# Attention items of 256 queries and two key tiles, in one unbroken chain over six attentions

**Trace summary.** How to read it: one execution, slowest core, us unless ns; L and a number is a source line. 1 busy time by engine, 2 the same in 40 slices (tenths; PEclk the granted TensorE clock), 3 DMA queues, 4 the chain that set the end, 5 groups by cost and what they waited for, 6 DMA issues and landing times.

```text
span 1069.4 us, 20858 instructions; the slowest of 8 cores (1061.1 to 1069.4 us)
## 1 busy us (share of the span) xinstructions
PE 876.0 (82%) x7932; PEld 427.3 (40%) x7932; DVE 545.8 (51%) x964; ACT 631.2 (59%) x792; POOL 349.7 (33%) x407
## 2 busy tenths in 40 slices
PE   2456479899699989989989678588879888999994
PEld 0243244444354444434433344333344345444441
DVE  0136536567545767543635144454237375575546
ACT  0142666667465555657666757765577876666662
POOL 0225524034024235413420144332154232532413
PEclk9988699999899989999999699898889989999998
DMA  9798800205500000320223169312123001110102
GB/s 210 223 241 183 216 12 2 80 2 44 57 21 1 21 11 21 109 90 11 73 84 97 41 116 193 63 38 91 1 47 65 1 2 41 41 60 2 53 27 99
DMA packets 41299, 74.54 MB, mean 70 GB/s; under 512 B 8880, under 2 KB 17328, under 8 KB 41200
## 3 DMA queue, kind: packets, MB, share of 16 engines
q1 hardware_dynamic: 27600, 53.12, 16.1%
q0 software_dynamic: 13600, 20.09, 12.7%
HBM read 79.90 MB, written 9.45 MB: 84 GB/s over the span
## 4 chain that ended last, share of the span: by engine, by line
PE 57%; DVE 13%; ACT 12%; issue 7%; DMA 5%; POOL 4%; SPq 1%; DVEq 0%; another core or an unknown queue 0%; ACTq 0%; POOLq 0%
PE pp L795 11%; PE pp L947 10%; PE pp L983 10%; PE pp L861 8%; ACT pt L1174 6%; PE pp L766 5%; PE pp L745 4%; DMA xb<-xs 3%; PE pp L704 3%; ACT junk L1044 2%; PE pp L681 2%; PE pp L661 1%; DVE R L1230 1%; ACT xn L1055 1%; DVE R L1299 1%
## 5 line engine op out<-in xcount | busy, mean ns | idle before, releaser
L1174 ACT ACTIVATE pt<-pp 128x1024 bf16<-128x1024 f32 x448 | 455.0, 1024 | 254.9 <-PE pp L947 238.6
L795 PE MATMUL pp<-xn,wi 128*128 128x512 bf16 x672 | 170.2, 387 | 1.6 <-DVE R L1407 0.6
L947 PE MATMUL pp<-qg,kv 64*128 64x512 bf16 x576 | 117.9, 406 | 44.3 <-ACT pt L1174 41.8
L983 PE MATMUL pp<-kv,pt 128*128 128x65 bf16 x2304 | 125.1, 199 | 8.1 <-DVE R L1530 4.5
L983 PEld LDWEIGHTS pp<-kv,pt 128*128 128x128 bf16 x2304 | 89.8, 100 | 78.3 <-issue 74.7
L1708 POOL TENSOR_TENSOR xb<-R,xb 128x512 f32<-128x512 f32 x60 | 76.1, 1275 | 89.8 <-DVE R L1444 88.2
L947 PEld LDWEIGHTS pp<-qg,kv 64*128 64x128 bf16 x576 | 27.9, 93 | 150.5 <-ACT pt L1174 89.5
L1628 POOL TENSOR_SCALAR ss<-ss 128x8 f32<-128x8 f32 x42 | 10.6, 252 | 220.0 <-DVE ss L1270 219.8
L795 PEld LDWEIGHTS pp<-xn,wi 128*128 128x128 bf16 x672 | 59.3, 99 | 57.2 <-issue 4.4
L1635 POOL TENSOR_TENSOR rs<-ss,half 128x8 f32<-128x8 f32 x42 | 70.8, 1686 | 9.0 <-POOL ss L1628 8.7
L1444 DVE TENSOR_TENSOR R<-pp,gbc 128x512 f32<-128x512 f32 x64 | 43.3, 687 | 52.3 <-PE pp L861 46.8
(11 more groups left out here) (193 smaller groups left out, 1292.6 us busy)
## 6 DMA issues: line engine op xcount, KB each, us to landing
wo<-w_ada SPq DMA_DIRECT2D x48, 256.0 KB, 5.3
qg<-w_ada SPq DMA_DIRECT2D x48, 256.0 KB, 4.1
xb<-xs SPq DMA_DIRECT2D x5, 2048.0 KB, 16.0
wi<-w_in POOLq DMA_DIRECT2D x2, 3072.0 KB, 33.9
wi<-w_in POOLq DMA_DIRECT2D x4, 1024.0 KB, 27.0
ys<-xb SPq DMA_DIRECT2D x8, 512.0 KB, 2.7
mixf<-rows POOLq DMA_DIRECT2D x14, 256.0 KB, 7.5
gbc<-gsc SPq DMA_DIRECT2D x6, 512.0 KB, 4.2
```

What stands on the lines that cost most here:

```text
L795: mm = first(e.matmul(banks[b], lhsT=wi[:, k, FEATS[name]:FEATS[name] + 128], rhs=xn_of(t)[:, k, :], start=(k == 0), stop=(k == 7)))
L947: mm = e.matmul(banks[st + ab], lhsT=KT[64 * ab:64 * ab + 64, kt * 128:(kt + 1) * 128], rhs=q[64 * ab:64 * ab + 64, j, :], start=True, sto ...
L983: mm = e.matmul(banks[4 + ab][:, 66 * i:66 * i + 65], lhsT=pt[:, idx % NPT, ab * 512 + i * 128:ab * 512 + (i + 1) * 128], rhs=V[:, vt, ab, ...
L1174: e.activation(out=pt[:, idx % NPT, :], in_=pp[:, st * 512:(st + 2) * 512], func=AF.Exp, scale=0.125)._wait_ge(*at("st", a, idx)).then_inc ...
```

**Timings so far.**

| what | value |
|---|---|
| time, median of 2 | 1081.26 us (1078.06 to 1084.47) |
| profiled execution, its own time / span | 1071.0 / 1069.4 us |
| spans of the 8 cores | 1061.1 to 1069.4 us |
| TensorE (PE) busy, share of span | 876.0 us, 82% |
| ScalarE (ACT) / VectorE (DVE) / GpSimd (POOL) busy | 631.2 / 545.8 / 349.7 us |
| the 448 exponentials (L1174), 128x1024 | 1024 ns each; from 124.3 to 1042.8 us |
| reciprocal, division, gating at a segment's end (L1527, L1530, L1538) | 203, 692, 751 ns |
| chain that ended last, by engine | PE 57%, DVE 13%, ACT 12%, issue 7%, DMA 5% |

**Computes.**

```python
def _attend(q, k, v):
...
        s = jnp.einsum('bqkgd,btkd->bkgqt', qblk, k).astype(jnp.float32) * scale
        p = jax.nn.softmax(s, axis=-1)
        return jnp.einsum('bkgqt,btkd->bqkgd', p.astype(v.dtype), v)
...
def _layer(x, mod, norm_g, w_in, q_g, k_g, conv_w, conv_b, pool_w, pool_scale, w_out,
           angs, ctx_k, ctx_v):
...
    xn = _rmsnorm(x, norm_g) * (1 + scl) + shift
    proj = xn @ w_in
...
    attn = _attend(q, k_all, v_all) * jax.nn.silu(z_a)
    conv = b_c * _short_conv(c_c * h_c, conv_w, conv_b) * jax.nn.silu(z_c)
    pool = _pool_mix(u_p, pool_w, pool_scale) * jax.nn.silu(z_p)
    out = jnp.concatenate([attn, conv, pool], axis=-1) @ w_out
    return x + gate * out, k, v
```

**Change tried.** An item becomes two key tiles for 256 queries (a half, `h`) of a pair of heads: four score matmuls of 256 columns and eight value matmuls of 65. There are 448 items as before, and 74 segments. Two items' scores are issued together in all attentions (banks 0 and 1, and 2 and 3); values go to bank 4 alone, and filler to banks 5, 6 and 7. The values of items g-2 and g-1 follow the scores of g and g+1, each with its filler behind it, and items are counted over all attentions, so nothing is drained between two of them. ScalarE does both exponentials of a pair and then the units of both. VectorE gates half as many queries at a time, and the two halves alternate in `att`, `R4` and `rcp`. The output products of rows 0 and 1 of the last group move from after the last attention into it. The products of the modulation (`MA`), when issued in an attention, no longer hold a bank between their two parts: a second VectorE instruction adds them. Shorter edits of the bookkeeping (buffer waits, gate vector loads) are left out here.

```diff
-LEAD, TAIL = 1, 1
+LEAD, TAIL = 0, 0
...
-PAIRED = (S1[0],)
...
-SHORT = [(P0, j, (0, 1)) for j in range(4)], [(P1, j, (0, 1)) for j in range(4)]
-LONG = {t: [(t, j, ALL_KEYS) for j in range(4)] for t in LATENT}
-SEGMENTS = dict(LONG)
-SEGMENTS[S0[1]] = LONG[S0[1]][0:2] + SHORT[0] + LONG[S0[1]][2:4]
-SEGMENTS[S0[0]] = ([(S0[0], j, FIRST_KEYS[S0[0]]) for j in (0, 1, 2)] + [(S0[0], 3, FIRST_KEYS[S0[0]] + LAST_KEYS[S0[0]])]
-                   + [(S0[0], j, LAST_KEYS[S0[0]]) for j in (0, 1, 2)])
-SEGMENTS[S1[0]] = [(S1[0], 0, FIRST_KEYS[S1[0]]), (S1[0], 1, FIRST_KEYS[S1[0]]), (S1[0], 2, FIRST_KEYS[S1[0]] + LAST_KEYS[S1[0]]), (S1[0], 3, ALL_KEYS),
-                   (S1[0], 0, LAST_KEYS[S1[0]]), (S1[0], 1, LAST_KEYS[S1[0]])]
-SEGMENTS[S1[1]] = LONG[S1[1]][0:2] + SHORT[1] + LONG[S1[1]][2:4]
+AHEAD = 2
+SCORE_BANKS = ((0, 1), (2, 3))[0:AHEAD]
+VALUE_BANKS = (4,)
+FILLER_BANKS = (5, 6, 7)
+
...
+SEGMENTS = {
+    S0[0]: (split_segments(S0[0], (0, 1, 2), 0, FIRST_KEYS) + split_segments(S0[0], (0, 1, 2), 1, FIRST_KEYS)
+            + segments_of(S0[0], 0, (3,)) + split_segments(S0[0], (0, 1, 2), 0, LAST_KEYS)
+            + segments_of(S0[0], 1, (3,)) + split_segments(S0[0], (0, 1, 2), 1, LAST_KEYS)),
+    S0[1]: segments_of(S0[1], 0) + segments_of(P0, 0) + segments_of(P0, 1) + segments_of(S0[1], 1),
+    S0[2]: segments_of(S0[2], 0) + segments_of(S0[2], 1),
+    S0[3]: segments_of(S0[3], 0) + segments_of(S0[3], 1),
+    S1[0]: (split_segments(S1[0], (0, 1), 0, FIRST_KEYS) + split_segments(S1[0], (0, 1), 1, FIRST_KEYS)
+            + segments_of(S1[0], 0, (2, 3)) + split_segments(S1[0], (0, 1), 0, LAST_KEYS)
+            + segments_of(S1[0], 1, (2, 3)) + split_segments(S1[0], (0, 1), 1, LAST_KEYS)),
+    S1[1]: segments_of(S1[1], 0) + segments_of(P1, 0) + segments_of(P1, 1) + segments_of(S1[1], 1),
+}
 
 
 def attention_items(a):
 
-    return [(s, t, j, kt, n == 0, n == len(kts) - 1) for s, (t, j, kts) in enumerate(SEGMENTS[a]) for n, kt in enumerate(kts)]
...
+    return [(s, t, j, h, kts[n:n + 2], n == 0, n + 2 == len(kts)) for s, (t, j, h, kts) in enumerate(SEGMENTS[a]) for n in range(0, len(kts), 2)]
+
+
+ITEMS = [(a,) + item for a in LATENT for item in attention_items(a)]
+BASE = {a: [x[0] for x in ITEMS].index(a) for a in LATENT}
+
...
-    out, n = {}, len(attention_items(a))
-    for end, s in segment_ends(a).items():
-        if ends_head(a, s) and end < n:
-            short = s + 1 < len(SEGMENTS[a]) and len(SEGMENTS[a][s + 1][2]) == 2
-            out[end + (1 if short else 3)] = SEGMENTS[a][s][0:2]
-    return out
-
...
-
-HEADS = [SEGMENTS[a][s][0:2] for a in LATENT for s in sorted(segment_ends(a).values()) if ends_head(a, s)]
+    t, j, h, kts = SEGMENTS[a][s]
+    return whole_segment(t, kts) or any(x[0:3] == (t, j, h) for x in SEGMENTS[a][:s])
+
+
...
         ("O", P1, 2, 1), ("F", P1, 1), ("O", P1, 3, 0), ("idle", 2), ("O", P1, 3, 1), ("f", S1[1], "h0"), ("f", S1[1], "c0"), ("f", S1[1], "h1"),
         ("f", S1[1], "c1"), ("F", P1, 2), ("idle", 1), ("PO", S1[1], 1), ("f", S1[1], "zc0"), ("f", S1[1], "b0"), ("PO", S1[1], 0),
-        ("f", S1[1], "zc1"), ("f", S1[1], "b1"), ("idle", 6), ("OA", S1[1], 0, 0), ("OA", S1[1], 0, 1), ("OA", S1[1], 1, 0), ("OA", S1[1], 1, 1)]),
-    (None, [("OA", S1[1], 2, 0), ("AT", S1[1], 3), ("F", P1, 3), ("O", S1[1], 0, 0), ("O", S1[1], 0, 1), ("O", S1[1], 1, 0), ("O", S1[1], 1, 1),
-        ("O", S1[1], 2, 0), ("OA", S1[1], 2, 1), ("O", S1[1], 2, 1), ("OA", S1[1], 3, 0), ("O", S1[1], 3, 0), ("F", S1[1], 0), ("O", S1[1], 3, 1),
-        ("F", S1[1], 1), ("F", S1[1], 2), ("F", S1[1], 3)]),
+        ("f", S1[1], "zc1"), ("f", S1[1], "b1"), ("O", S1[1], 0, 0), ("O", S1[1], 0, 1), ("O", S1[1], 1, 0), ("O", S1[1], 1, 1),
+        ("F", P1, 3), ("F", S1[1], 0), ("OA", S1[1], 2, 0), ("OA", S1[1], 2, 1), ("OA", S1[1], 3, 0)]),
+    (None, [("OA", S1[1], 3, 1), ("AT", S1[1], 3, 1), ("F", S1[1], 1), ("O", S1[1], 2, 0), ("O", S1[1], 2, 1), ("O", S1[1], 3, 0), ("O", S1[1], 3, 1),
+        ("F", S1[1], 2), ("F", S1[1], 3)]),
 ]
 HALVES = {
...
-TAIL_BANKS = (0, 1, 5, 4, 4)
-GATE_STARTS = [t for i, t in enumerate(O_ORDER) if not i or t[0:2] != O_ORDER[i - 1][0:2]]
+O_ORDER = [u[1:3] for u in uses(("O",)) if u[2] in (0, 2) and u[3] == 0]
+TAIL_BANKS = (0, 1)
...
             def take(key, *freed_by):
                 order = ring_banks[0]
-                if order[ring[0] % len(order)] == held[0]:
+                while order[ring[0] % len(order)] == held[0]:
                     ring[0] += 1
                 b = order[ring[0] % len(order)]
                 ring[0] += 1
-                if key[1] != "at":
-                    held[0] = b
                 bank_of[key] = b
                 keep[0], free[0] = free[0], freed[b]
                 freed[b] = list(freed_by)
...
+                whole = (l, n) in MODS_WHOLE
+                if kk == 0 or not whole:
+                    b = take(("ma", l, n, kk), ("dve_mv", l, n, 1 if whole else kk))
+                    held[0] = b if whole else None
+                b = bank_of[("ma", l, n, 0 if whole else kk)]
                 if kk == 0 and (l, n) == MOD_ORDER[0]:
                     e.wait_ge(*at("dve_scs"))
...
+            def attended(a, j, h):
+                e.wait_ge(*at("dve_at", a, j, h))
+                b = take((a, "at", j, h), ("dve_am", a, j, h))
+                p = HEADS.index((a, j, h)) % 2
+                for i in range(2):
+                    tr = first(e.transpose(bankb[b][:, i * 128:(i + 1) * 128], att[:, 2 * p + i, :], identb[:]))
+                tr.then_inc(*up("acc", a, "at", j, h))
                 yield
 
...
+            def scores(g):
+                a, s, t, j, h, kts, start, stop = ITEMS[g]
+                KT, V = kv_of(t)
+                q = qT(t)
+                st = SCORE_BANKS[g % AHEAD][0]
+                wait_once(("dve_qt", t, 2 * h + 1))
+                if t[0] == "P":
+                    wait_once(("act_kt", t))
+                elif kts[0] in FIRST_KEYS.get(t, ()):
+                    wait_once(("act_kt", FIRST_READY[t]))
+                    if kts[0] >= 16:
+                        wait_once(("act_ck", t[1]))
+                else:
+                    wait_once(("act_kt", (K1 if t[1] else K0)[3]), ("act_ck", t[1]))
+                before = [ev for b in (st, st + 1) for ev in freed[b]]
+                wait(*[ev for n, ev in enumerate(before[:-1]) if ev != before[-1] and ev not in before[:n]])
+                for kk, kt in enumerate(kts):
+                    for ab in range(2):
+                        k0 = (2 * h + kt) * 128 if t[0] == "P" else kt * 128
+                        mm = e.matmul(banks[st + ab][:, kk * 256:(kk + 1) * 256], lhsT=KT[64 * ab:64 * ab + 64, k0:k0 + 128],
+                                      rhs=q[64 * ab:64 * ab + 64, j, h * 256:(h + 1) * 256], start=True, stop=True)
+                        if (kk, ab) == (0, 0) and before:
+                            mm._wait_ge(*at(*before[-1]))
+                mm.then_inc(*up("st", g))
+                freed[st] = freed[st + 1] = [("act_exp", g)]
+
+            def values(g):
+                a, s, t, j, h, kts, start, stop = ITEMS[g]
+                KT, V = kv_of(t)
+                b = VALUE_BANKS[SEGMENT_LIST.index((a, s)) % len(VALUE_BANKS)]
+                if start:
+                    wait(*freed[b])
+                wait_once(("dve_ones", t if t[0] == "P" else t[1]))
+                if t[0] == "P":
+                    wait_once(("act_v", t, 1))
+                elif kts[0] in FIRST_KEYS.get(t, ()):
+                    wait_once(("act_v", FIRST_READY[t], 1))
+                    if kts[0] >= 16:
+                        wait_once(("d_cv", t[1]))
+                else:
+                    wait_once(("act_v", (K1 if t[1] else K0)[3], 1), ("d_cv", t[1]))
+                if g >= len(ITEMS) - AHEAD:
+                    e.wait_ge(*at("act_exp", g))
+                for kk, kt in enumerate(kts):
+                    vt = 2 * h + kt if t[0] == "P" else kt
+                    for ab in range(2):
+                        for i in range(2):
+                            c = 66 * (2 * ab + i)
+                            x = ab * 512 + kk * 256 + i * 128
+                            mm = e.matmul(banks[b][:, c:c + 65], lhsT=pt[:, g % NPT, x:x + 128], rhs=V[:, vt, ab, 0:65],
+                                          start=(start and (kk, ab, i) == (0, 0, 0)), stop=(stop and (kk, ab, i) == (1, 1, 1)), skip_group_check=True)
+                mm.then_inc(*up("pv", g))
+                if stop:
+                    freed[b] = [("dve_o", a, s)]
+
             def attention(a, plan):
-                items = attention_items(a)
-                n = len(items)
+                n = len(attention_items(a))
                 counts, ends = spread(a, plan)
-                turned = turned_at(a)
                 feed = stream(plan)
-                paired = a in PAIRED
-                ahead = 2 if paired else 1
-                asked = set()
```

(181 more changed lines are left out.)

233 lines of the change are left out of this document (62 added, 171 removed).

**Forecast.** The prediction took TensorE to bound the attentions. Its terms, 32 + 4 + 8 - 18 - 9 = 17 us off 1081, gave 1064 us as likeliest, with 1042 to 1090 us as the range.

**After the run.** Slower: a run takes 4.1% more time than it did.

The changed kernel takes 1123.59 us (median of 11) where the kernel before takes 1075.41 us (median of 10): a ratio of 1.0413, interval 1.0369 to 1.0457, so some 44 us slower. The mean granted TensorE clock fell as well, from a median of about 0.93 on both dies to about 0.90.

What follows compares the result with a forecast made beforehand.

Steps and rivals of the forecast that it cites:

- that wait was 7.1 us; I add 18: Segment ends, 74 instead of 37 with one values bank: TensorE's wait for VectorE's reciprocal and division grows, 18 us added.
- strongest rival: Segment ends: VectorE over 1 us late at each of 74, bank 4 holds TensorE some 70 us, 1105 us; slower 0.12.
- 9 us for three filler banks and an order written for a slower TensorE: Filler in the attentions: some freed time turns into waits for VectorE, 9 us added.
- 32 us for pairing: Scores in the attentions: a second pair of score banks removes most of the 47.8 us wait for the exponential, 32 us off.
- nothing is drained between attentions: Between attentions: not draining gives about 4 us.
- about nothing: Score matmuls: 256 columns cost 105 ns each against 205 for 512, so four cost what two did.
- The tail: Last 60 us, 17 of them idle: moving half the output products ahead of the last exponential gives about 8 us.

**Why the prediction was wrong.**

It forecast 1064 us, a gain of 17 us, with 1042 to 1090 us as the range; the kernel takes 1123.59 us, above the range and on the other side of no change.

**The main cause.** TensorE waits 59.2 us at segment ends for the one PSUM bank that takes the value products (9.5 us before). VectorE frees it, in VectorE's order, and at 74 ends instead of 37. With the scores of one item issued at a time and four filler banks, a second values bank alone brings the kernel from 1134.17 to 1098.75 us and these waits from 36.3 us to none. With two items' scores issued together and two filler banks it brings 26 us and takes away 45.4 us of waits. It is the largest of the losses, some 37 us. How much it is in the changed kernel's own arrangement, pairs with three filler banks, no run can show, since that would need a ninth bank.

**The step that failed: "that wait was 7.1 us; I add 18".** The 18 us are about half a microsecond for each of the 37 new ends, which is the duration of what frees the bank, 0.2 us of reciprocal and 0.4 us of division. What counts is what VectorE is committed to before it comes to them. In the longest wait, of 8.0 us, the two instructions took 0.6 us and the row norm ahead of them, with its wait for ScalarE and GpSimd, nearly all the rest. The wait for VectorE grew by 49.7 us. The 16 one-item context segments, which the step counted as the worst, show only two waits of 0.31 us; fourteen ends of long or split segments hold 52.7 us. Putting the gating ahead of the unit before it at nine ends halved the wait, to 29.1 us, and cores with an equal granted clock of 0.90 to 0.915 became some 20 us faster.

The Trainium skill, "TensorE: Matmul & The Clock Gate", section "Architectural detail: the array is 16× 32×32, not 1× 128×128", says that ScalarE's and VectorE's queues are strictly first in, first out. The trace agrees: VectorE was idle for 9.0 us and began none of the gating's instructions, whose input was ready for the last 5.2 us of them.

The prediction had named a way of failing that is near to this one as its strongest rival, gave it 70 us and a time of 1105 us, and gave slower a chance of 0.12. Two things in it were off. It had VectorE late at each of the 74 ends, because ScalarE does its units only after both exponentials; in fact a few ends with long units ahead hold the wait, and 36.3 us of it are there without pairing. And its sum doesn't come out: 70 us in place of 18, with the other terms kept, gives 1116 us, which is near to what was measured.

**The second miss: 9 us for three filler banks and an order written for a slower TensorE.** Going from four filler banks to three cost 23 us with one item's scores at a time (1134.17 to 1154.47 us), and the filler's waits for VectorE rose from 5.6 to 15.6 us. With two filler banks, in pairs, the kernel took 1237.44 us, and the filler waited 83.5 us for VectorE against 25.6 us with three; small edits of order are in that figure too. In these runs a bank of this ring was worth more the fewer there were.

The Trainium skill, "Perfetto Trace Analysis", section "Matmul Optimizations", advises to see that all eight PSUM banks are used. The runs agree where a bank lay idle: with one values bank, one item's scores at a time and bank 5 unused the kernel took 35 us more than with bank 5 as a second values bank. The changed kernel itself uses all eight, so for it the question is what each is used for.

**The third: 32 us for pairing.** The waits of the scores for the exponential did fall by 44 us (51.7 to 7.9). With the bank counts kept equal, pairing all six attentions brought 37 us, but one of the six was paired before: giving that up had cost it 13.7 us, and pairing it again brought 9.7 us. What pairing adds to the kernel before is then some 22 us by the cores' medians, 24 us in layer 0 and nothing in the last attention. That nothing is drained between attentions, priced at 4 us, was not measured apart; it is in every run with halved items.

**What held.** Halving the items was put at "about nothing". Four matmuls of 256 columns take 0.41 us busy (119.5 us for 1152), as two of 512 did (117.9 us for 576), and with nothing paired, two values banks and four filler banks layer 0's four attentions take 625.6 us against 626.8 before (from first exponential to first exponential, medians of eight cores). The unbroken chain is in these figures, so the halving itself may cost what that gained, a few us. That this kernel as a whole is some 21 us slower than the kernel before (1098.75 us, ratio 1.02) is not the halving's doing there: 13.7 us lie in the attention that was no longer paired, 5.7 us in the last attention and the tail; what makes these 5.7 us is open. The tail was priced at 8 us: from the start of the last exponential to the end it was 26.6 us (1042.8 to 1069.4) and is 19.9 us (1098.3 to 1118.2), 6.7 us less. But the work went into the last attention, and the two together take no less in any run (186.1 us before, 191.8 us at best), so a net gain of that term isn't shown.

So pairing took the waits away that it was meant to, and the banks that it took from the values and the filler cost 60 us against its 37.

**What to carry to other kernels.**

When an accumulator in PSUM has no second bank, ask at each of its hand-overs what the engine that frees it has in front of the freeing, with the waits of that, not how long the freeing takes; and count the hand-overs that a finer tiling adds. A fixed order of units is tuned to its segment ends: moving them puts them behind other units, and a few ends with long chains ahead made up nearly all of this wait (52.7 of 59.2 us). When a kernel that changed several things is taken apart, look at each stage: here a loss that seemed to come from finer items lay in the one stage that had been paired before. Banks are one budget: before spending two on look-ahead, price the ones that are given up by runs that change one count at a time.

**What the runs showed that was not expected.**

Issuing two items' score matmuls together made them cheaper: at the higher clock eight of 256 columns in a row took 0.61 us where four took 0.39. Over the run the same 1152 matmuls are 95.4 us busy in pairs and 119.5 us with one item at a time. It is the same with 512 columns in the kernel before: four in a row, in its paired attention, took 0.61 us and two 0.39. That busy time has modelled ends, so it is an upper bound for what was gained.

TensorE's clock was lower where it idled more. In the stretch from 600 to 750 us the granted clock was 0.88 with 113.75 us of matmuls before, and 0.83 with 106.92 us after; from 300 to 450 us it was 0.98 with 142.36 us and 0.94 with 125.00 us. In the traces of these two kernels' slowest cores the granted clock is either 0.50 or 1.00, that is 1.2 or 2.4 GHz. Of the time in which TensorE was busy, 107 us lay at the lower level before and 151 us after, by the clock records of the same cores. Two matmuls of 512 columns take 1.04 us at the lower level and 0.59 at the higher, so the 44 us more of it cost some 19 us, an estimate. That is not a loss beside the others but a part of them: a wait is paid for once in its own length and again in the slower work behind it.
